# First loads reissued from one queue, squares added before their sum, a weight split moved, and two table copies reordered in a decoder trunk

**Profile.** The page is one execution under the profiler, slowest core; times in us unless marked ns, Lnnn a source line. Parts: engine busy times, 40 slices in busy tenths (PEclk is TensorE's granted clock), DMA queues, the critical chain, the costliest instruction groups (busy, mean ns, idle before and its releaser), DMA issues.

```text
span 1691.0 us, 24313 instructions
## 1 busy us (share of the span) xinstructions
PE 1616.2 (96%) x10080; PEld 1390.2 (82%) x10080; DVE 1250.8 (74%) x1422; ACT 923.7 (55%) x1061; POOL 61.8 (4%) x55
## 2 busy tenths in 40 slices
PE   5989999999999999999999999999999999999995
PEld 5988995898999988788977888888888888888884
DVE  3686645557888875645468898888888888898883
ACT  4645333445344431243557677767767776777762
POOL 0002130000000010000000000000000000000000
PEclk8999999999999999999999999999999999999998
DMA  5433011643456469454249999989899998989960
GB/s 209 149 148 112 1 51 50 249 176 150 165 206 206 131 232 239 169 219 174 107 174 395 369 364 362 359 343 376 345 365 357 370 360 339 373 352 368 355 250 26
DMA packets 39027, 411.97 MB, mean 244 GB/s; under 512 B 5184, under 2 KB 5184, under 8 KB 9600
## 3 DMA queue, kind: packets, MB, share of 16 engines
q1 hardware_dynamic: 33712, 390.74, 60.3%
q0 software_dynamic: 4048, 14.55, 2.7%
q10 hardware_dynamic: 1152, 5.06, 0.8%
HBM read 398.80 MB, written 11.53 MB: 243 GB/s over the span
## 4 chain that ended last, share of the span: by engine, by line
PE 78%; DVE 11%; DMA 4%; ACT 4%; issue 2%; POOL 0%; DVEq 0%; ACTq 0%; POOLq 0%
PE ps L1270 19%; PE ps L1272 19%; PE ps L1271 19%; DMA s_w<-arena 4%; PE ps L1285 3%; PE ps L1332 3%; DVE arena L2404 3%; PE ps L1604 1%; PE ps L1453 1%; PE ps L1439 1%; PE ps L1996 1%; PE ps L1971 1%; DVE ring_rounded L2398 1%; PE ps L1686 1%; PE ps L1525 1%
## 5 line engine op out<-in xcount | busy, mean ns | idle before, releaser
L2740 DVE TENSOR_TENSOR ring_rounded<-ring,arena_rounded 128x2048 fp32r<-128x2048 f32 x132 | 301.5, 2285 | 44.0 <-ACT arena_rounded L1181 44.0
L1271 PE MATMUL ps<-ring_rounded,arena_rounded 128*128 128x512 f32 x704 | 277.1, 394 | 0.0
L1181 ACT ACTIVATE arena_rounded<-ring 128x2048 fp32r<-128x2048 f32 x132 | 252.0, 1910 | 0.0
L1270 PE MATMUL ps<-arena_rounded 128*128 128x512 f32 (+1 forms) x664 | 229.6, 346 | 3.8 <-DVE h_rounded L2362 2.7
L1272 PE MATMUL ps<-arena_rounded,ring_rounded 128*128 128x256 f32 x720 | 203.1, 282 | 0.0
L1233 ACT ACTIVATE arena<-ps 128x256 f32<-128x256 f32 x88 | 33.9, 385 | 227.6 <-PE ps L1272 201.8
L1271 PEld LDWEIGHTS ps<-ring_rounded,arena_rounded 128*128 128x128 f32 x704 | 132.4, 188 | 29.6
L1270 PEld LDWEIGHTS ps<-arena_rounded 128*128 128x128 f32 x664 | 125.7, 189 | 18.7 <-issue 3.2
L1271 PE MATMUL ps<-ring_rounded,h_rounded 128*128 128x512 f32 x352 | 139.2, 396 | 0.0
L1272 PE MATMUL ps<-arena_rounded,memn_rounded 128*128 128x512 f32 x352 | 138.4, 393 | 0.0
L1272 PEld LDWEIGHTS ps<-arena_rounded,ring_rounded 128*128 128x128 f32 x720 | 136.2, 189 | 0.0
(11 more groups left out here) (430 smaller groups left out, 3845.3 us busy)
## 6 DMA issues: line engine op xcount, KB each, us to landing
ring<-moe_dram SPq DMA_DIRECT2D x88, 2048.0 KB, 7.8
ring<-moe_dram SPq DMA_DIRECT2D x88, 1024.0 KB, 7.4
ring<-dense_dram SPq DMA_DIRECT2D x31, 2048.0 KB, 8.2
ring<-ffn_dram SPq DMA_DIRECT2D x11, 3072.0 KB, 11.3
s_w<-arena POOLq DMA_DIRECT2D x16, 512.0 KB, 11.0
ring<-s_w SPq DMA_DIRECT2D x4, 2048.0 KB, 12.2
ring<-s_k SPq DMA_DIRECT2D x32, 128.0 KB, 19.6
x<-x_dram ACTq DMA_DIRECT2D x1, 1024.0 KB, 4.9
```

The costliest lines, as they stand in the source:

```text
L1181: act.activation(high_part, words, ACT.Copy).then_inc(S("weights_high"), 1)
L1270: pe.matmul(out, rows, high_part, start=start, stop=False, skip_group_check=True)
L1271: pe.matmul(out, rows, low_part, start=False, stop=False, skip_group_check=True)
L2740: dve.tensor_tensor(rest, words, in_float32(high_part), ALU.subtract).then_inc(S("weights_low"), 1)
```

**Old kernel.**

| what | value |
|---|---|
| time, median of 3 | 1693.88 us |
| profiled execution: time, span | 1692.81 us, 1691.0 us |
| TensorE (PE) busy | 1616.2 us, 96% |
| VectorE (DVE), ScalarE (ACT) busy | 1250.8 us, 923.7 us |
| mean granted clock of TensorE | 0.987 |
| PE, DVE, ACT busy in 0 to 24 us | 6.34, 10.00, 11.80 us |
| PE busy in 24 to 46, in 46 to 100 us | 22.00, 53.73 us |
| PE, DVE, ACT busy in 500 to 600 us (feed-forward) | 94.39, 83.80, 43.33 us |
| w_lora: issued at, median to landing | 5.63 us, 7.8 us |
| GB/s moved, 2.5 to 17.5 us, in slices of 2.5 us | 402 410 422 431 447 424 |

**Computes.**

```python
def rmsnorm(x, g, eps=NORM_EPS):
    y = xf * lax.rsqrt(jnp.mean(xf * xf, axis=-1, keepdims=True) + eps)
    return y * g

mem_n = rmsnorm(mem, mem_norm_g)
h = rmsnorm(x, mix_norm_g[0])
x = x + ab_mixer(h, ab_w_in, ...)         # p = h @ w_in; low-rank columns wd, ad, gd, then r, k, v, ...
x = x + cross_attention(rmsnorm(x, xattn_norm_g[0]), mem_n, ...)
h = rmsnorm(x, ffn_norm_g[0])
x = x + (silu(h @ w_gate) * (h @ w_up)) @ w2      # 11 steps of 256 hidden columns here
h = rmsnorm(x, mix_norm_g[1])
x = x + s5_mixer(h, ...)                  # 64 complex-diagonal systems, tables in 8 pieces
x = x + cross_attention(...)
x = x + moe_swiglu(...)                   # top 2 of 8 experts
return rmsnorm(x, final_norm_g)
```

**Modification.** The first loads are issued by SyncE instead of ScalarE: x, then (after x is there) the parameters, `w_lora`, `w_r`, then the constants and mem, then `w_k`, then the small weights and the router. VectorE adds the eight blocks of squares to one, and TensorE sums this one with a matrix of ones made by a memset. Both halves of the split of `w_lora` stand ahead of the root and the normalisation. The first low-rank product runs its high-part passes as blocks of h arrive, and its low-part passes behind them. In the feed-forward part ScalarE copies the S5 kernels ahead of its wait for the gate (Silu), and GpSimd stores `W1` of a piece after `W2` of the next one.

```diff
@@ -237,6 +237,8 @@
         fg = [nrm[:, :], rstd[:, :]]
 
         fh_high, fh_low = ([sq_rounded[:, 4 * part + 2 * i:4 * part + 2 * i + 2, :] for i in range(2)] for part in range(2))
+        first_ones = ar(0, P)
+        square_sums = ar(1024, 1536).rearrange("p (n t) -> p n t", t=T)
         in_high = vN_rounded.rearrange("p c (n t) -> p (c n) t", t=T)
         early_high = [ring_rounded[i // 2][:, 0, DENSE + 1024 * (i % 2):DENSE + 1024 * (i % 2) + 1024] for i in range(4)]
         lora_words = KT * 160
@@ -661,8 +663,16 @@
 
         @block.sync
         def _(sp):
+            sp.dma_start(x[:, :, :], A["x"]).then_inc(S("x_loaded"), 16)
             sp.wait_ge(S("x_loaded"), 16)
+            sp.dma_start(par[:, :], A["par"]).then_inc(S("parityloaded"), 16)
             for name, slot, src, freed in stream:
+                if name == "w_k":
+                    sp.dma_start(con[:, :, :].rearrange("p n c -> p (n c)"), A["con"][:, 0:N_CONST * P]).then_inc(S("con_loaded"), 16)
+                    sp.dma_start(memn[:, :, :], A["mem"]).then_inc(S("mem_loaded"), 16)
+                if name == "w_v":
+                    sp.dma_start(spare(0, 1536), A["smallw"]).then_inc(S("smallw_loaded"), 16)
+                    sp.dma_start(router_flat[:, :], A["router"]).then_inc(S("router_loaded"), 16)
                 if freed:
                     sp.wait_ge(*freed_by(freed))
                 if name.startswith("s5_"):
@@ -729,17 +739,24 @@
 
             pool.wait_ge(*is_filled("xo0_11"))
             pool.memset(ar(9120, 2048)[0:S5_M, :], 0.0).then_inc(S("s5_zeros"), 1)
+
+            def store_w1(p):
+                cols = slice((p % 4) * 1024, (p % 4 + 1) * 1024)
+                pool.wait_ge(*was_read(f"re_{p}"))
+                pool.wait_ge(*was_read(f"im_{p}"))
+                pool.dma_start(dW1[p // 4][:, cols], ar(8096, 1024)).then_inc(S("W1_stored"), 16)
+
             for p in range(PIECES):
                 pool.wait_ge(S("s5_cw"), p + 1)
                 cols = slice((p % 4) * 1024, (p % 4 + 1) * 1024)
                 pool.dma_start(dW2[p // 4][:, cols].rearrange("p (g w c) -> p g w c", g=PIECE, w=2),
                                sCW[:, :, :, 1:TAU + 1, :].rearrange("p g w k m -> p g w (k m)")).then_inc(S("W2_stored"), 16)
+                if p:
+                    store_w1(p - 1)
                 pool.wait_ge(*was_read(f"k0_{p}"))
                 pool.wait_ge(*was_read(f"k1_{p}"))
                 pool.dma_start(dK[p // 2, :, :, 8 * (p % 2):8 * (p % 2) + 8, :], sK).then_inc(S("K_stored"), 16)
-                pool.wait_ge(*was_read(f"re_{p}"))
-                pool.wait_ge(*was_read(f"im_{p}"))
-                pool.dma_start(dW1[p // 4][:, cols], ar(8096, 1024)).then_inc(S("W1_stored"), 16)
+            store_w1(PIECES - 1)
 
             pool.wait_ge(*is_filled("norm_mix1"))
             pool.memset(sq[:, :, :], 0.0).then_inc(S("states_zero"), 1)
@@ -760,13 +777,6 @@
 
         @block.scalar
         def _(act):
-            act.dma_start(x[:, :, :], A["x"]).then_inc(S("x_loaded"), 16)
-            act.dma_start(con[:, :, :].rearrange("p n c -> p (n c)"), A["con"][:, 0:N_CONST * P]).then_inc(S("con_loaded"), 16)
-            act.dma_start(par[:, :], A["par"]).then_inc(S("parityloaded"), 16)
-            act.dma_start(memn[:, :, :], A["mem"]).then_inc(S("mem_loaded"), 16)
-            act.dma_start(spare(0, 1536), A["smallw"]).then_inc(S("smallw_loaded"), 16)
-            act.dma_start(router_flat[:, :], A["router"]).then_inc(S("router_loaded"), 16)
-
             linked = [0]
 
             def link(ins):
@@ -797,9 +807,9 @@
 
             act.wait_ge(S("x_loaded"), 16)
             squares(x)
-            root("norm_mix0")
             act.wait_ge(*arrived("w_lora"))
             act.activation(lora_high, ring[:, 0, 0:lora_words], ACT.Copy).then_inc(S("lora_high"), 1)
+            root("norm_mix0")
             for b in range(4):
                 act.wait_ge(S("norm_scaled"), 2 * b + 2)
                 act.activation(in_high[:, 2 * b:2 * b + 2, :], h[:, 2 * b:2 * b + 2, :], ACT.Copy).then_inc(S("in_high"), 1)
@@ -1100,6 +1110,8 @@
                 if what == "split":
                     round_ffn_weights(n)
                 elif what == "hidden":
+                    if rest[0] == 0 and 0 <= n - TABLES_LAG < PIECES:
+                        copy_s5_kernels(n - TABLES_LAG)
                     name, count = f"f{n}_{rest[0]}", 2 * n + rest[0]
                     act.wait_ge(S("gate_scaled"), count + 1)
                     act.activation(fg[rest[0]], fg[rest[0]], ACT.Silu).then_inc(S("gated"), 1)
@@ -1109,9 +1121,7 @@
                         act.wait_ge(S("ffn_used"), FFN_GRANULES.index((n - 2, 5)) + 1)
                     act.activation(fh_high[n % 2][:, rest[0], :], fg[rest[0]], ACT.Copy).then_inc(S("hidden_high"), 1)
                 elif 0 <= n - TABLES_LAG < PIECES:
-                    if rest[0] == 0:
-                        copy_s5_kernels(n - TABLES_LAG)
-                    else:
+                    if rest[0]:
                         copy_s5_turned(n - TABLES_LAG)
 
 
@@ -1260,6 +1270,7 @@
         @block.tensor
         def _(pe):
             def norm_sum(name, before):
+                pe.wait_ge(S("con_loaded"), 16)
                 for k in range(KT):
                     pe.wait_ge(S("squares"), before + k // 2 + 1)
                     last = pe.matmul(bank(name)[:, 0:T], ones, sq[:, k, :], start=(k == 0), stop=(k == KT - 1))
@@ -1353,18 +1364,25 @@
                     last.then_inc(filled(name), 1)
 
 
-            pe.wait_ge(S("con_loaded"), 16)
-            norm_sum("norm_mix0", 0)
+            pe.wait_ge(S("squares_added"), 1)
+            pe.matmul(bank("norm_mix0")[:, 0:T], first_ones, square_sums[:, 5, :], start=True, stop=True).then_inc(filled("norm_mix0"), 1)
             pe.wait_ge(S("lora_low"), 1)
             w_high, w_low = (a.rearrange("p (k n) -> p k n", k=KT) for a in (lora_high, lora_low))
             for name, i, c0, c1 in (("wd_ad", 0, 0, 32), ("wd_ad", 1, 32, 64), ("gd", 0, 64, 160)):
+                out_ = bank(name)[0:c1 - c0, i * T:(i + 1) * T]
+                if (name, i) == ("wd_ad", 0):
+                    for k in range(KT):
+                        pe.wait_ge(S("in_high"), k // 2 + 1)
+                        pe.matmul(out_, w_high[:, k, c0:c1], in_high[:, k, :], start=(k == 0), stop=False, skip_group_check=True)
+                        pe.matmul(out_, w_low[:, k, c0:c1], in_high[:, k, :], start=False, stop=False, skip_group_check=True)
+                    for k in range(KT):
+                        pe.wait_ge(S("in_low"), k // 2 + 1)
+                        pe.matmul(out_, w_high[:, k, c0:c1], h_rounded[:, k, :], start=False, stop=(k == KT - 1), skip_group_check=True)
+                    continue
                 for k in range(KT):
-                    if (name, i) == ("wd_ad", 0):
-                        pe.wait_ge(S("in_low"), k // 2 + 1)
-                    last = three_products(bank(name)[0:c1 - c0, i * T:(i + 1) * T], w_high[:, k, c0:c1], w_low[:, k, c0:c1],
+                    last = three_products(out_, w_high[:, k, c0:c1], w_low[:, k, c0:c1],
                                           in_high[:, k, :], h_rounded[:, k, :], start=(k == 0), stop=(k == KT - 1))
-                if (name, i) != ("wd_ad", 0):
-                    last.then_inc(filled(name), 1)
+                last.then_inc(filled(name), 1)
             project_early("w_r", in_high)
             norm_sum("norm_mem", 4)
             project_early("w_k", in_high)
@@ -2084,14 +2102,19 @@
                 if split:
                     in_rest(KT // 2 - 1)
 
+            dve.memset(first_ones, 1.0)
+            for b in range(2):
+                dve.wait_ge(S("squares"), 2 * b + 2)
+                link(dve.tensor_tensor(square_sums[:, 2 * b:2 * b + 2, :], sq[:, 4 * b:4 * b + 2, :], sq[:, 4 * b + 2:4 * b + 4, :], ALU.add))
+            link(dve.tensor_tensor(square_sums[:, 0:2, :], square_sums[:, 0:2, :], square_sums[:, 2:4, :], ALU.add))
+            dve.tensor_tensor(square_sums[:, 5, :], square_sums[:, 0, :], square_sums[:, 1, :], ALU.add).then_inc(S("squares_added"), 1)
             dve.wait_ge(S("parityloaded"), 16)
             dve.tensor_scalar(omu[:, :], par[:, MU0:MU1], -1.0, 1.0, ALU.mult, ALU.add).then_inc(S("omu_ready"), 1)
             lb = pc("lb", 0, P, 4)
             dve.tensor_tensor(lbs[:, 0, :], lb, lb, ALU.subtract).then_inc(S("lb_shifted"), 1)
-            dve.wait_ge(S("x_loaded"), 16)
-            normalise("norm_mix0", x, "mix0", h, split=True)
             dve.wait_ge(S("lora_high"), 1)
             dve.tensor_tensor(lora_low, ring[:, 0, 0:lora_words], lora_high.bitcast(F32), ALU.subtract).then_inc(S("lora_low"), 1)
+            normalise("norm_mix0", x, "mix0", h, split=True)
             early_rest("w_r", range(4))
             dve.wait_ge(S("lb_exp"), 1)
             link(dve.reciprocal(lbs[:, 0, :], lbs[:, 1, :]))
```

**Predicted.** The prediction took PE as the bound nearly throughout, with gains only where it idles: 1693.9 us before, minus 5.0 at the start and 6.3 beside the S5 tables, gives 1682.6 us, with a range of 1678.5 to 1689.

**After the run.** Run time went down by 0.72%.

The changed kernel takes 1682.87 us (median of 4 runs, 1681.21 to 1683.15) against 1694.16 us before (median of 4); the ratio is 0.9928, 95% interval 0.9916 to 0.9939. The medians lie 11.3 us apart; the ratio, which is not their quotient, makes it 12.2 us (10.3 to 14.2). The forecast was 1682.6 us.

The account below looks back on a forecast made before the run.

Parts of the forecast that it names:

- The two places where time is won: Where PE idles: at the kernel's start, 5 us, and beside the S5 tables, 6.3 us.
- The start: Up to w_r: earlier reciprocal, w_lora's rest 1.4 us earlier, low-rank passes while h arrives; together 5 us.
- The sum: Start estimate: squares' sum near 10.8, reciprocal near 12.8 us; 24 slow and 36 fast passes end near 29.1, not 34.1.
- The whole shift should last: Behind the start: PE stays fed and its progress issues w_k, so the whole 5 us should last.
- named the clock as a danger: At the start: PE's broken activity could keep its clock low through w_r, costing some 12 us.
- The tables: Beside the S5 tables: PE's eight 0.9 us waits for kernel copies, 7.3 us in all, go; 6.3 us counted as gain.
- the reordered stores release their buffers no later: Beside the S5 tables: the new store order frees buffers no later than before; no gain of its own counted.
- the return of waits that I had forecast: Beside the S5 tables: with DVE 84% busy, some of the 7.3 us returns as waits for weight splits, leaving 6.3.
- The other side: In w_r: about 130 passes at 0.21 instead of 0.12 us, little from tables, 1696 us; no chance of its own.

**Why the prediction was right, and where it was not.**

The predicted time, 1682.6 us, agrees with the measured 1682.87 us. The two places where time is won were named rightly. But the gain beside the feed-forward steps was put too low, the claim that the start's gain lasts was wrong, and these two misses cancel nearly: that the number came out to 0.3 us is luck.

**Main cause.** The kernel is faster by 11.3 us in the medians, 12.2 us by the ratio, for two reasons. Beside the feed-forward steps PE no longer waits for the S5 kernel copies and for late weight splits: with this part of the change alone the kernel was 9.7 us faster (ratio 0.9943, interval 0.9926 to 0.9961). And the start is shorter: with the start alone it was 5.8 us faster (ratio 0.9966, interval 0.9950 to 0.9983). The two make 15.4 us, more than the whole change gives (12.2 us, and 11.2 us when it was measured again on another chip). The intervals are wide enough to hide the difference. The traces suggest where it goes: a fall of PE's clock near 260 us, which by the mean clock struck half of the executions with the start alone and nine of ten with the whole change.

**The start was forecast to give 5 us; it gave 6.0 us in the trace and 4.4 to 7.0 us in others.** The sum took the reciprocal to begin 1.3 us earlier; it began 0.87 us earlier, since the sum of squares was ready at 11.11 us, not 10.8, and `w_lora` split from 10.25 us, not 9.8. As argued, the table load stands behind the copy of `w_lora` and the root behind both. The sum then let PE's clock rise near 24.8 us, after 36 of the 72 low-rank passes; in this trace it rose near 22.4 us, after about 24, and `w_r` began at 28.16 us, not 29.1. That moment is not a fixed size. In the profiles of the start alone and of the whole change measured again, `w_r` begins at

```profile
29.79 0.28 PE L1274 MATMUL ps<-vN_rounded,ring_rounded 128*128 128x256 f32 x1
27.14 0.28 PE L1281 MATMUL ps<-vN_rounded,ring_rounded 128*128 128x256 f32 x1
```

though the passes start within 0.5 us of each other (17.09 and 16.62 us): the pace went from 0.21 to 0.12 us a pass between 25 and 26 us in the first and between 19 and 21 us in the second. In two profiles of the changed kernel with throwaway products added further on, near 250 us, `w_r` began at 29.07 and 27.13 us. So the 5 us lie within what the executions show, and no run says what sets the moment.

**"The whole shift should last" failed.** I held that a start that is followed by a busy PE carries its gain to the end. In the trace it was carried to 100 us, 4.7 us of it to 250 us, and nothing past 272 us: PE's granted clock fell to half in the read-out of the recurrence, where PE waits twice for 0.9 and 0.7 us between short products, and the same passes then took 4.9 us longer. That these waits are needed for the fall was tested: with seven throwaway products put into them, the clock stayed at 1.00 there in both profiles, and the kernel took 1679.59 and 1679.91 us on two chips, against 1684.87 us for the whole change beside the second. By the ratios that pair is only 2.5 us apart, with intervals that overlap; but the mean clock was 0.988 or more in all ten filled executions and in one of ten unfilled ones. The waits are not enough by themselves: the kernel before has the same two and kept its clock there. With the old start the fall was in none of three profiles; with the new start and the waits unfilled it was in all three. With the start alone, half of twelve executions took 1687 to 1691 us and half 1694 to 1697 us, in step with their mean clock; so it is a matter of the single execution, with odds that the start seems to shift, and I can't say by what. Nor is the old start free of such losses: five of 21 executions of the kernel before took 1699 to 1705 us at mean clocks of 0.980 to 0.983, and no trace shows where they lost it. I had named the clock as a danger, but only ahead of `w_r`. The Trainium skill, "TensorE: Matmul & The Clock Gate", Part 1: The HAM clock gate, says that "the default state is throttled, and activity releases the throttle". The fill fits this: with PE busy for 21.13 us instead of 19.66 of the same 22 us the clock stayed at 1.00, in place of 0.89 and 0.52.

**The tables were forecast to give 6.3 us, after 1 us had come back as waits for splits; they gave 9.7.** The 7.3 us of waits for the copies went as said. But the waits for splits fell from 2.5 to 0.9 us instead of rising. The step that failed is the sentence that the reordered stores release their buffers no later, which put the stores at nothing: they release them much sooner. Before, the store of `W2` was issued behind that of `W1` and 1.3 us behind a weight load of 3 MB; it landed after 11.7 us in the median, and DVE waited 5.7 us in five pieces for it ahead of the next output map. In the new order it is issued 2.9 us ahead of the load, lands in 3.8 us, and nobody waits. With the copies moved and the stores left in their old order, the kernel was only 5.6 us faster (ratio 0.9967, interval 0.9956 to 0.9977), and PE's waits for splits rose to 5.9 us: the return of waits that I had forecast, and more of it. So about 4 to 5 us of the gain belong to the order of the stores.

By the traces it is the weight load that goes with a slow store, and not another store ahead of it in the queue: the `W1` store of the changed kernel is issued when `W2` has landed, but 1.4 us behind the load, and takes 11.1 us in the median. No run moved the load, so this is read from the traces and not tested. As an estimate from the Trainium skill, "DMA: Bandwidth & Descriptors", Anatomy of one DMA — SWDGE (gpsimd) path, which fits such a transfer by 2.0 us and its bytes at 436 GB/s, a store of 512 KB takes 3.2 us; the 3.8 us measured ahead of the load are near it, the 11.1 and 11.7 us beside the load are not.

**The other side** was a low clock through `w_r`, for 1696 us. `w_r` ran at the high level in all five profiles with the new start. Behind it, near 60 us, a fall did follow in three of them (granted 0.50 in 60 to 66 us, 0.52 and 0.76 in 57 to 64 us); the lead over the kernel before shrank there from 4.4 to 1.2 us, from 7.0 to 3.9 and from 7.1 to 5.4: a cost of 1.7 to 3.2 us, not 12. No profile with the old start has it. Slower than before did not come about.

**What to carry to other kernels.**

Time won ahead of a stage with short products and small waits is not safe until PE's clock in that stage has been looked at: the granted clock by stretches shows it, and filling the waits with throwaway products held it here. A small store that somebody waits for should be issued ahead of a large load, not beside it: look at what the other queues have on their way when it is issued, and not only at its own queue. Take more than one execution before a trace of a clock fall is read as a property of the kernel: half of twelve executions of one kernel differed from the other half by 7 us. An effect of 4 us in 1690 needs the mean clock of each execution beside its time.

**What the runs showed of the hardware.**

- PE's granted clock fell to half behind a stretch where PE was busy most of the time and idle for 0.9 us at most at a time (8.42 of 10 us busy in 250 to 260 us). The same waits left it at 1.00 in the kernel before; with seven short products in the gaps it stayed high in both profiles.
- With the new start it rose between 20 and 26 us, in five profiles whose first passes start within 0.5 us of each other. The column of the granted clock reads 1.00 for 16 to 22 us of the trace after, while the passes stand 0.21 us apart as at the low level (in the kernel before the same pace goes with 0.50): ahead of the first recorded change the pace of the passes tells the clock, not the column.
- One store of 512 KB from GpSimd landed in 3.8 us when issued ahead of a 3 MB weight load and in 11.1 to 11.7 us (medians) when issued 1.3 to 1.4 us behind it, with or without another store just ahead in its own queue. Stores of 128 KB took 3.2 us behind the load and 6.1 us beside it.
